# Forget logits formed group by group, attended values in another PSUM bank, turns placed apart, and five copies on ScalarE

## The chip, the cores and the metric

One Trainium2 chip, eight cores, one program on each and nothing exchanged between them. Seven cores hold the prompt (74 query rows each, called OWN, of a window of 512 key slots, WIN), the eighth the sample. The metric is the device time of the slowest core, in microseconds (us), median of several executions.

## The reference

One layer of a hybrid encoder trunk, in float32. What matters of it here:

```
mod = silu(c) @ w_ada + b_ada ; shift, scale, gate = split(mod, 3)
h = rmsnorm(x) * (1 + scale) + shift
z = h @ w_in      # q, k, v, f_logit, g_a, glu_in, g_b, m_a, m_b
logf = log_sigmoid(f_logit + b_f)         # 8 heads: 8 columns of w_in
attn = softmax(q k^T / sqrt(128) + (F_q - F_k)) v   # q, k rms-normed, F = cumsum(logf)
y_a = attn * silu(g_a)
u = glu(glu_in) ; cv = silu(layernorm(depthwise_conv31(u))) ; y_b = cv * silu(g_b)
x += gate * (W_out (sigmoid(m_a) * (W_oA y_a) + sigmoid(m_b) * (W_oB y_b)))
```

## The kernel before

**Weights.** They stream from HBM in pieces of 512 KB (448 KB for the first key pieces) through a ring of 12 slots (`w_raw`), in one order written out ahead (STREAM). SyncE (SP) issues a piece as soon as the slot 12 pieces back is used. ScalarE (ACT, L709) rounds a piece to `w_hi`, VectorE (DVE, L901) subtracts to get `w_lo`, up to seven pieces ahead of TensorE (PE), and PE multiplies three passes: hi by hi, lo by hi, hi by lo. PE therefore needs a piece landed, split by ACT, and split by DVE.

**Order.** A planner (`make_plan`) works out from rough durations at which piece n each engine does a small stage (a turn, a score, a softmax). On ACT the stages of step n come ahead of the split of the piece that is a lead ahead of n; on DVE and PE likewise. Every engine does its list strictly in order. `begins(us, n)` and `follows(us, n)` give the step so many us later.

**Phases, with the times of core 5.** (1) To 149 us: eight groups of modulation. In group g PE multiplies the conditioning vector by `w_ada` (L1247, into columns 0 to 255 of PSUM bank 7, called B_SS), DVE copies the rows out (`rows_out`, L948), PE turns them into columns (`mod_columns`, L1263), and ACT writes four parts of `x_t`, the modulated h of two 128-row blocks (L747; each part adds one to `h_ready`). ACT and DVE then split h into `h_hi` and `h_lo` (`hidden_low`, L941). In between PE multiplies the first seven banks of keys and values (`first_keys`, L1276). (2) To 163 us the last of these. (3) 163 to 170 us: the forget logits, 8 blocks of eight matmuls of 32x512 (L1298) over the whole bank B_SS. (4) To about 510 us: chunk pieces (q, ga, gl, gg, gb, L1451), key and value pieces (L1432), gate pieces on DVE (L914), and between them, for each head t of 8: k_square, k_sum (L1350, bank B_SS), k_root, k_norm, scores (L1369 to L1372, banks 4 to 6), score_max, exp (L844), turn of v (L1320, bank 3, called B_TURN), v_tok, turn_probs (L1379), copies to `p_t` (ACT L851, DVE L1130 and L1131), values (L1388, into bank B_AV = 6) and attend (DVE, y_a, L1139). The depthwise convolution of two halves runs on GpSimd (POOL, L679 and L685); each half starts when the turned u has been added into `ext` (DVE L1073, stage conv_in). `channel_sum` (PE L1329, bank B_SS) needs both halves. (5) Then pa, pb and out pieces (L1468, L1481).

**The waits around the change.** A key or value of a late head is formed in bank 2 (B_KV) and copied to `kv_raw` by ACT (`keep_kv`, L817); the next such piece's first matmul waits for that copy. Turns of q, u, gb and v share B_TURN, and each waits until the one before was read. Scores need banks 4 to 6, and one of them is B_AV:

```
B_KV, B_TURN, B_SC, B_SS = 2, 3, 4, 7
B_AV = B_SC + 2
...
    if t:
        pe.wait_ge(pt_ready, 3 * t)
        pe.wait_ge(attended, t)
```

## Time and profile before

| what | value |
|---|---|
| median of 3 runs (range) | 655.01 us (653.58 to 655.18) |
| the profiled execution | 660.6 us |
| its slowest core's span (core 5) | 658.9 us |
| spans of the other cores | 648.2 to 654.4 us |
| busy on core 5: PE, PEld, DVE, ACT, POOL | 91%, 61%, 72%, 55%, 26% |
| mean DMA rate on core 5 | 292 GB/s |

The profiled execution is longer than the median by 5.6 us; 1.7 us of its time lie outside the span. Shares are of the whole span; what bounds one stretch is read from that stretch. PEclk is the granted share of TensorE's full clock. In a timeline row, the bracket says how long the engine had been idle ahead of it, and what it waited for.

### The profile page before, as it was taken

The numbers are of one execution on the slowest core, as the hardware profiler recorded it, in microseconds if no ns is written. First come the engines' busy times: TensorE is split into PE (matmuls) and PEld (weight loads), VectorE is DVE, ScalarE is ACT, GpSimd is POOL, SyncE is SP. The second block draws the span as 40 slices with busy tenths as digits, with TensorE's granted clock in tenths as the row PEclk, the third lists the DMA queues.
The fourth block names the chain that finished last, engine by engine and source line by source line (L and its number), as shares of the span: only waits on it lengthen the run. The fifth ranks groups of instructions, "written<-read, shape, count | busy, mean of one in ns | idle before, by whom it ended". The sixth has DMA issues, their size and how long they took to land.

```text
span 658.9 us, 8482 instructions; the slowest of 8 cores (648.2 to 658.9 us)
## 1 busy us (share of the span) xinstructions
PE 601.9 (91%) x3138; PEld 400.2 (61%) x3138; DVE 471.9 (72%) x515; ACT 364.5 (55%) x443; POOL 172.2 (26%) x147
## 2 busy tenths in 40 slices
PE   5469999999999799889979999999989899799986
PEld 4136566667576577567747786776556556456553
DVE  3423343338477767778789877978889798998895
ACT  5323333338456645544654465665867986665663
POOL 2000000000000000089999202999980000200000
PEclk9659999999999899979979999999999999899999
DMA  8999999999799899969987898977998999999993
GB/s 239 307 333 310 328 328 320 332 322 314 236 285 305 254 277 272 314 205 263 282 301 218 281 338 255 321 263 232 310 315 281 334 340 312 340 332 309 338 332 112
DMA packets 56937, 192.53 MB, mean 292 GB/s; under 512 B 9966, under 2 KB 10350, under 8 KB 56383
## 3 DMA queue, kind: packets, MB, share of 16 engines
q1 hardware_dynamic: 56896, 191.99, 92.2%
q8 instruction: 25, 0.41, 0.3%
q14 instruction: 16, 0.13, 0.1%
HBM read 190.62 MB, written 1.34 MB: 291 GB/s over the span
## 4 chain that ended last, share of the span: by engine, by line
PE 45%; DMA 25%; POOL 12%; DVE 9%; ACT 4%; issue 3%; SPq 2%; POOLq 0%; ACTq 0%; DVEq 0%
DMA w_raw<-in_w 21%; PE ps L1451 14%; PE ps L1432 9%; POOL acc L685 6%; POOL taps L679 6%; PE ps L1276 6%; PE ps L1468 5%; DVE w_lo L901 5%; DMA x_t<-in_x 2%; ACT w_hi L709 2%; PE ps L1481 2%; PE ps L1372 2%; PE ps L1247 2%; DMA past_k<-in_past_k 1%; PE ps L1388 1%
## 5 line engine op out<-in xcount | busy, mean ns | idle before, releaser
L901 DVE TENSOR_TENSOR w_lo<-w_raw,w_hi 128x1024 fp32r<-128x1024 f32 (+1 forms) x242 | 317.3, 1341 | 102.0 <-ACT w_hi L709 100.9
L709 ACT ACTIVATE w_hi<-w_raw 128x1024 fp32r<-128x1024 f32 (+1 forms) x242 | 248.1, 1049 | 148.9 <-DMA w_raw<-in_w 100.9
L679 POOL TENSOR_TENSOR taps<-ext,conv_w 128x296 f32<-128x296 f32 x62 | 76.9, 1242 | 322.2 <-DVE ext L1073 317.7
L1451 PE MATMUL ps<-w_hi,h_hi 128*74 128x512 f32 (+1 forms) x288 | 115.4, 401 | 2.9 <-DVE w_lo L901 2.8
L1451 PE MATMUL ps<-w_lo,h_hi 128*74 128x512 f32 (+1 forms) x288 | 112.7, 391 | 0.0
L1451 PE MATMUL ps<-w_hi,h_lo 128*74 128x512 f32 (+1 forms) x288 | 112.6, 391 | 0.0
L685 POOL TENSOR_TENSOR acc<-taps,acc 128x296 f32<-128x296 f32 x58 | 85.0, 1465 | 0.0
L1432 PE MATMUL ps<-h_hi,w_hi 128*128 128x512 f32 x144 | 58.5, 407 | 3.6 <-ACT kv_raw L817 3.6
L1451 PEld LDWEIGHTS ps<-w_hi,h_hi 128*74 128x74 f32 (+1 forms) x288 | 42.7, 148 | 29.8 <-DVE w_lo L901 9.0
L1432 PE MATMUL ps<-h_lo,w_hi 128*128 128x512 f32 x144 | 57.6, 400 | 0.0
L1432 PE MATMUL ps<-h_hi,w_lo 128*128 128x512 f32 x144 | 57.3, 398 | 0.0
L1451 PEld LDWEIGHTS ps<-w_lo,h_hi 128*74 128x74 f32 (+1 forms) x288 | 42.7, 148 | 23.3
L1451 PEld LDWEIGHTS ps<-w_hi,h_lo 128*74 128x74 f32 (+1 forms) x288 | 42.8, 149 | 19.4
L1247 PE MATMUL ps<-w_raw,c_pad 128*32 128x256 f32 x512 | 40.2, 432 | 13.4 <-DMA w_raw<-in_w 12.1
L1276 PE MATMUL ps<-h_hi,w_hi 128*128 128x512 f32 x112 | 46.4, 415 | 0.0
L1276 PE MATMUL ps<-h_lo,w_hi 128*128 128x512 f32 x112 | 44.2, 395 | 0.0
L1276 PE MATMUL ps<-h_hi,w_lo 128*128 128x512 f32 x112 | 44.0, 393 | 0.0
L914 DVE SCALAR_TENSOR_TENSOR gate_acc<-w_raw,c_silu,gate_acc 128x1024 f32<-128x1024 f32 x30 | 41.9, 1396 | 0.0
L1247 PEld LDWEIGHTS ps<-w_raw,c_pad 128*32 128x32 f32 x512 | 13.9, 117 | 37.8 <-DMA w_raw<-in_w 25.2
L747 ACT ACTIVATE x_t<-x_t,shift_s,scale_c 128x448 f32<-128x448 f32 x16 | 12.1, 758 | 42.4 <-DVE scale_c L958 42.4
L1432 PEld LDWEIGHTS ps<-h_hi,w_hi 128*128 128x128 f32 x144 | 28.0, 194 | 10.1 <-issue 4.1
L1432 PEld LDWEIGHTS ps<-h_hi,w_lo 128*128 128x128 f32 x144 | 28.0, 195 | 6.1
(189 smaller groups left out, 734.5 us busy)
## 6 DMA issues: line engine op xcount, KB each, us to landing
...
```

Source lines behind the costliest of these rows:

```text
L679: pool.tensor_tensor(taps[:, w % 2], ext[:, four, w:w + OWN], conv_w[:, four, w:w + 1].broadcast_to([P, HC, OWN]), ALU.mult).then_inc(conv ...
L685: pool.tensor_tensor(acc[:] if w < W else cv[:, four], taps[:, (w - 1) % 2], acc[:] if w > 1 else conv_w[:, four, W:W + 1].broadcast_to([P ...
L709: act.activation(w_hi[:, s % PARTS, 0:w], w_raw[:, n % RING, 0:w], ACT.Copy).then_inc(hi_ready, 1)
L901: dve.tensor_tensor(w_lo[:, n % RING, 0:w], w_raw[:, n % RING, 0:w], w_hi[:, s % PARTS, 0:w].bitcast(F32), ALU.subtract).then_inc(lo_ready, 1)
L914: ins = dve.scalar_tensor_tensor(out=dst, in0=w_raw[:, n % RING], scalar=c_silu[:, k:k + 1], in1=dst, op0=ALU.mult, op1=ALU.add)
L1247: mm = pe.matmul(ps[TC * j:TC * (j + 1), B_SS, 0:2 * P], c_pad[:, CK * q + kk], w_raw[:, n % RING, 2 * P * j:2 * P * (j + 1)], start=(q == ...
L1276: mm = pe.matmul(ps[:, j], w[:, P * j:P * (j + 1)], x[:, k], start=(k == 0 and m == 0), stop=(k == KT - 1 and m == 2))
L1372: mm = pe.matmul(ps[0:OWN, b, 0:n], qn[:, t], past_k[:, at - WIN:at - WIN + n] if at else kn[:], start=False, stop=True)
L1432: mm = pe.matmul(ps[:, B_KV], w[:, P * kk:P * (kk + 1)], x[:, k], start=(k == 0 and m == 0), stop=(k == KT - 1 and m == 2))
L1451: mm = pe.matmul(ps[0:WIN - first, chunk_bank(name, c)], x[:, k, first:WIN], w[:, CW * kk:CW * (kk + 1)], start=(k == 0 and m == 0), stop= ...
L1468: mm = pe.matmul(ps[0:OWN, 2 * (j % 2) + b], x[:, k], w[:, CW * kk:CW * (kk + 1)], start=(k == 0 and m == 0), stop=(k == H - 1 and m == 2))
L1481: mm = pe.matmul(ps[0:OWN, B_F + j % 2], x[:, k], w[:, CW * kk:CW * (kk + 1)], start=(k == 0 and m == 0), stop=(k == KT - 1 and m == 2))
```

## The change

1. **Forget logits by group.** For groups 0 to 6, PE forms their part from float32 `x_t` at the start of group g+1 (four matmuls of 32x256, into columns 256 to 511 of B_SS), and DVE adds them up in `f_rows` (now 128x256). The last group's part is formed after the keys from `h_hi` and `h_lo` (eight matmuls of 32x256).
2. **Attended values in bank 7.** B_AV is B_SS. Scores of head t no longer wait until head t-1 was attended; values wait for it instead, and for the Ln that reads the key sums (`k_logged`); key sums wait for attended values.
3. **Turns apart.** Turn v(0) moves from step 102 to step 92. A turn of v no longer stands within 4.5 us of a chunk's turn: v(2) from step 134 to 136, v(6) from 190 to 192. With them `keep_kv(3, 1)` on ACT moves from behind exp(0) at step 104 to step 102, and k_sum(4) from step 138 to 137.
4. **Copies on ScalarE.** q_cols (2), the tail of the convolution (2), the second and third copy to `p_t` (8 each) and gate_row (4) go from DVE to ACT.

```diff
+F_COLS = WIN // 2
-B_AV = B_SC + 2
+B_AV = B_SS
-            at("dve", n + 1, "q_cols", c)
+            at("act", n + 1, "q_cols", c)
+            at("act", n + 2, "conv_tail", c)
-        n = max(begins(0, b), kept.get((t, 1), first), begins(5, d))
+        n = max(begins(0, b) if t else first + 12, kept.get((t, 1), first), begins(5, d))
+        for m in chunk_turns:
+            if m <= n < follows(4.5, m):
+                n = follows(4.5, m)
-        at("act", n + 1, "probs_first", t)
-        at("dve", n + 1, "probs_second", t)
+        at("act", n + 1, "turned_probs", t)
+        at("dve", n + 1, "probs_inverse", t)
-        at("dve", n + 1, "gate_row", j)
+        at("act", n + 1, "gate_row", j)
...
+                if k // 2 < GROUPS - 1:
+                    dve.wait_ge(f_used, k // 2 + 1)
                 dve.tensor_tensor(h_lo[:, k], x_t[:, k], h_hi[:, k].bitcast(F32), ALU.subtract).then_inc(h_lo_ready, 1)
...
+                if g == 1:
+                    dve.tensor_copy(f_rows[:], ps[:, B_SS, F_COLS:WIN]).then_inc(f_added, 1)
+                if g > 1:
+                    dve.wait_ge(f_added, g - 1)
+                    dve.tensor_tensor(f_rows[:], f_rows[:], ps[:, B_SS, F_COLS:WIN], ALU.add).then_inc(f_added, 1)
                 dve.tensor_copy(mod_rows[:, g % 2], ps[:, B_SS, 0:2 * P]).then_inc(rows_ready, 1)
...
+            def forget(g, at, parts):
+                for m, x in enumerate(parts):
+                    for odd in range(2):
+                        for half in range(2):
+                            j = 2 * odd + half
+                            mm = pe.matmul(ps[TC * j:TC * (j + 1), B_SS, at:at + F_COLS], wf[:, 2 * g + odd],
+                                           x[:, 2 * g + odd, F_COLS * half:F_COLS * (half + 1)].bitcast(F32),
+                                           start=(m == 0), stop=(m == len(parts) - 1))
+                return mm
             for g in range(GROUPS):
                 if g > 1:
                     first_keys(2 * g - 3, range(KV0))
+                if g:
+                    pe.wait_ge(wf_ready, 1)
+                    pe.wait_ge(h_ready, 4 * g)
+                    forget(g - 1, F_COLS, (x_t,)).then_inc(f_used, 1)
...
-            strips = P // TC
-            for k0 in range(0, KT, strips):
-                for m, x in enumerate((h_hi, h_lo)):
-                    for j in range(strips):
-                        mm = pe.matmul(ps[TC * j:TC * (j + 1), B_SS], wf[:, k0 + j], x[:, k0 + j].bitcast(F32),
-                                       start=(k0 == 0 and m == 0), stop=(k0 == KT - strips and m == 1))
-            mm.then_inc(f_done, 1)
+            forget(GROUPS - 1, 0, (h_hi, h_lo)).then_inc(f_done, 1)
...
             def channel_sum():
+                pe.wait_ge(attended, H)
...
# k_sum(t)
-                        pe.wait_ge(root_ready, t)
+                        pe.wait_ge(k_logged, t)
+                    if VALUES_BEFORE_SUM[t]:
+                        pe.wait_ge(attended, VALUES_BEFORE_SUM[t])
# scores(t)
-                        pe.wait_ge(attended, t)
# values(t)
+                    pe.wait_ge(k_logged, SUMS_BEFORE_VALUES[t])
+                    if t:
+                        pe.wait_ge(attended, t)
```

The order of the instructions shows it at three places. First PE at the end of the first keys. Before:

```order
L1276 MATMUL ps<-h_hi,w_lo 128x512
L1298 MATMUL ps<-h_hi,wf 32x512 x4
L1298 MATMUL ps<-h_lo,wf 32x512 x4
L1298 MATMUL ps<-h_hi,wf 32x512 x4
L1298 MATMUL ps<-h_lo,wf 32x512 x4
```

There are four pairs of such rows, then the first chunk piece. After, at the same place:

```order
L1292 MATMUL ps<-h_lo,w_hi 128x512
L1292 MATMUL ps<-h_hi,w_lo 128x512
L1302 MATMUL ps<-h_hi,wf 32x256 x4
L1302 MATMUL ps<-h_lo,wf 32x256 x4
L1481 MATMUL ps<-w_hi,h_hi 74x512
L1481 MATMUL ps<-w_hi,h_lo 74x512
```

And after, PE at the start of a group (before, the row L1302 is not there):

```order
L1292 MATMUL ps<-h_hi,w_lo 128x512
L1302 MATMUL ps<-x_t,wf 32x256 x4
L1263 MATMUL ps<-w_raw,c_pad 32x256 x24
L1292 MATMUL ps<-h_hi,w_hi 128x512
L1292 MATMUL ps<-h_lo,w_hi 128x512
```

Two blocks of four matmuls stay behind the keys, of half the columns; one block of four from `x_t` has come to the head of each of seven groups.

Second, ACT around the copy of the value of head 3 out of bank 2 (L817 before, L838 after) and the first exp (L844, L865). Before:

```order
L793 ACTIVATE z_sig<-ps 74x512
L709 ACTIVATE w_hi<-w_raw 128x1024 x3
L828 ACTIVATE sq<-kv_raw 128x512
L829 ACTIVATE sq_hi<-kv_raw 128x512
L700 ACT_TABLE_LOAD
L844 ACTIVATE probs,stat_sum<-ps,stat_neg 74x1088
L817 ACTIVATE kv_raw<-ps 128x512
L709 ACTIVATE w_hi<-w_raw 128x1024 x4
L851 ACTIVATE p_t<-ps 128x444
```

After:

```order
L814 ACTIVATE z_sig<-ps 74x512
L719 ACTIVATE w_hi<-w_raw 128x1024 x2
L838 ACTIVATE kv_raw<-ps 128x512
L719 ACTIVATE w_hi<-w_raw 128x1024
L849 ACTIVATE sq<-kv_raw 128x512
L850 ACTIVATE sq_hi<-kv_raw 128x512
L710 ACT_TABLE_LOAD
L865 ACTIVATE probs,stat_sum<-ps,stat_neg 74x1088
L719 ACTIVATE w_hi<-w_raw 128x1024 x4
L873 ACTIVATE p_t<-ps 128x444
L874 ACTIVATE p_t<-ps 128x148
L875 ACTIVATE p_t<-ps 64x74
```

The copy out of bank 2 now stands ahead of the exp, and the three copies to `p_t` stand together.

Third, PE around the turn of u of the first half (L1325 before, L1350 after) and that of v of head 2 (L1320, L1345). Before:

```order
L1451 MATMUL ps<-w_lo,h_hi 74x512
L1325 MATMUL ps<-ident,nat 128x104 x4
L1451 MATMUL ps<-w_hi,h_hi 74x512
L1451 MATMUL ps<-w_hi,h_lo 74x512
...
L1320 MATMUL ps<-ident,kv_raw 128x128 x4
L1432 MATMUL ps<-h_hi,w_hi 128x512
```

After:

```order
L1350 MATMUL ps<-ident,nat 128x104 x4
L1481 MATMUL ps<-w_hi,h_hi 74x512
...
L1462 MATMUL ps<-h_hi,w_hi 128x512
...
L1345 MATMUL ps<-ident,kv_raw 128x128 x4
L1481 MATMUL ps<-w_hi,h_hi 74x512
...
L1406 MATMUL ps<-ident,probs 128x74 x8
L1406 MATMUL ps<-ident,probs 64x74
L1378 MATMUL ps<-sq_hi,ones_r 128x512
```

The 24 matmuls of a whole key piece (L1462) now stand between the two turns; the turn of v is followed by one chunk piece, then by the turn of the probabilities, and k_sum(4) comes straight behind that.

## Rows read from the trace of the kernel before

**Rows 1.** Spans and granted clock of two cores.
```profile
core 5: 658.9 us, clock 0.962
core 6: 654.4 us, clock 0.971
```

**Rows 2.** Core 5 by stretch: us, busy PE, PEld, DVE, ACT, POOL; clock, DMA share, GB/s.
```profile
168.00:182.00 14.00, 14.00 (x78) 8.49 (x71) 7.60 (x9) 8.21 (x12) 0.00 (x0) 1.00 0.70 214
182.00:280.00 98.00, 92.48 (x443) 67.09 (x441) 73.92 (x87) 54.47 (x68) 0.00 (x0) 0.98 0.96 284
280.00:404.00 124.00, 116.88 (x559) 85.79 (x560) 101.67 (x104) 65.38 (x77) 81.62 (x62) 0.94 0.87 266
404.00:510.00 106.00, 102.44 (x490) 68.36 (x489) 92.54 (x79) 69.64 (x81) 81.78 (x62) 1.00 0.90 288
510.00:620.00 110.00, 104.05 (x446) 62.49 (x445) 98.07 (x94) 80.15 (x89) 4.53 (x1) 0.98 1.01 329
```

**Rows 3.** Forget logits in the chain of core 5; below, PE's timeline in the last group.
```profile
162.88 7.00 PE ps L1298 x64
...
145.16 0.64 PE L1247 MATMUL ps<-w_raw,c_pad 128*32 128x256 f32 x8 [0.75 <-DMA w_raw<-in_w]
145.72 0.50 PE L1276 MATMUL ps<-h_hi,w_hi 128*128 128x512 f32 x1
```

**Rows 4.** Core 5 near 219 us: timelines of PE and ACT, then two rows of the chain.
```profile
219.76 0.73 PE L1432 MATMUL ps<-h_hi,w_hi 128*128 128x512 f32 x1 [3.64 <-ACT kv_raw L817]
...
217.88 1.16 ACT L844 ACTIVATE probs<-ps,stat_neg 74x1088 f32<-74x1088 f32 x1
...
219.76 7.31 PE ps L1432 x24
...
233.61 5.44 PE ps L1432 x24
```

**Rows 5.** Core 5 near 282 us: PE's timeline, then the chain.
```profile
282.53 1.11 PE L1320 MATMUL ps<-ident,kv_raw 128*128 128x128 f32 x4 [3.27 <-DVEq L1075]
...
283.64 7.60 PE ps L1432 x24
```

**Rows 6.** Core 5 near 341 us: PE's timeline, then the chain at two heads.
```profile
341.38 1.16 PE L1369 MATMUL ps<-g_rows,sel 128*74 128x512 f32 x3 [4.59 <-DVE y_a L1139]
...
308.86 1.86 PE ps L1372 x6
...
342.86 3.52 PE ps L1372 x6
```

**Rows 7.** The same three places in PE's timeline on core 6.
```profile
221.08 0.76 PE L1432 MATMUL ps<-h_hi,w_hi 128*128 128x512 f32 x1 [2.53 <-ACT kv_raw L817]
...
282.37 1.12 PE L1320 MATMUL ps<-ident,kv_raw 128*128 128x128 f32 x4 [3.25 <-DVEq L1075]
...
337.98 0.70 PE L1369 MATMUL ps<-g_rows,sel 128*74 128x512 f32 x3 [2.47 <-DVE y_a L1139]
```

**Rows 8.** Second half of the convolution: the chain of core 5, GpSimd.
```profile
407.09 1.33 POOL taps L679 x2
...
410.70 1.55 POOL taps L679
...
490.46 0.84 POOL cv L685
```

**Rows 9.** Groups of DVE instructions, shapes apart: busy, mean ns, idle before.
```profile
L1130 DVE COPY p_t<-ps 128x148 f32<-128x148 f32 x8 | 2.3, 288 | 0.6 <-PE ps L1379 0.6
...
L948 DVE COPY mod_rows<-ps 128x256 f32<-128x256 f32 x8 | 3.4, 423 | 7.4 <-PE ps L1247 7.4
```

**Rows 10.** Modulation phase: the page's group of PE; the timeline of ACT; of PE.
```profile
L1247 PE MATMUL ps<-w_raw,c_pad 128*32 128x256 f32 x512 | 40.2, 432 | 13.4 <-DMA w_raw<-in_w 12.1
...
135.67 0.43 ACT L747 ACTIVATE x_t<-x_t,shift_c,scale_c 128x64 f32<-128x64 f32 x1
...
137.27 2.37 PE L1247 MATMUL ps<-w_raw,c_pad 128*32 128x256 f32 x40
```

More of the change, by code:

```diff
@@ L224, in make_plan @@
     kept = {}
+    chunk_turns = sorted(n for n, said in stages["pe"].items() for s in said if s[0] == "turn")
     def keep(h, v, n):
@@ L332 @@
 CHUNKS = [u[1:3] for u in STREAM if u[0] == "chunk" and u[3] == 0]
+SUMMED = [s for n in range(STEPS) for s in PLAN["pe"].get(n, []) if s[0] in ("k_sum", "values")]
+VALUES_BEFORE_SUM = [len([s for s in SUMMED[:SUMMED.index(("k_sum", t))] if s[0] == "values"]) for t in range(H)]
+SUMS_BEFORE_VALUES = [len([s for s in SUMMED[:SUMMED.index(("values", t))] if s[0] == "k_sum"]) for t in range(H)]
 TURNED = [s[1:] for n in range(STEPS) for s in PLAN["pe"].get(n, []) if s[0] == "turn"]
@@ L461, in build @@
         mask_in = place("mask_in", [P, KEYS], pr_at)
-        f_rows = place("f_rows", [P, WIN], pr_at)
+        f_rows = place("f_rows", [P, F_COLS], pr_at)
         pt_at = room(4 * KEY_T * OWN)
@@ L785, in stage @@
                     act.activation(q_sum[:], q_sum[:], ACT.Exp, scale=-0.5).then_inc(q_rooted, 1)
+                if what == "q_cols":
+                    c, = arg
+                    act.wait_ge(turned, turn_done("q", c))
+                    act.wait_ge(qgs_ready, 1)
+                    act.activation(qn[:, HC * c:HC * (c + 1)].rearrange("p h q -> p (h q)"), ps[:, B_TURN, 0:HC * OWN], ACT.Identity, scale=q_gs[:]).then_inc(qn_ready, 1)
+                    act.wait_ge(qn_ready, c + 1)
+                    act.sem_inc(turn_read, 1)
+                if what == "conv_tail":
+                    c, = arg
+                    act.wait_ge(u_ready, c + 1)
+                    act.activation(tail[:, HC * c:HC * (c + 1)], ext[:, HC * c:HC * (c + 1), EXT - PADW:EXT], ACT.Copy).then_inc(tail_ready, 1)
                 if what == "sigmoid":
@@ L845, in stage @@
                                    bias=stat_neg[0:OWN], accum_out=stat_sum[0:OWN]).then_inc(exp_done, 1)
-                if what == "probs_first":
+                if what == "turned_probs":
                     t, = arg
@@ L850, in stage @@
                         act.wait_ge(av_done, t)
+                    full = KEY_T - 7
                     act.activation(p_t[:, 0:6].rearrange("p j q -> p (j q)"), ps[:, B_SC, 0:6 * OWN], ACT.Copy).then_inc(pt_ready, 1)
+                    act.activation(p_t[:, 6:6 + full].rearrange("p j q -> p (j q)"), ps[:, B_SC + 1, 0:full * OWN], ACT.Copy).then_inc(pt_ready, 1)
+                    act.activation(p_t[0:LAST_T, KEY_T - 1], ps[0:LAST_T, B_SC + 1, full * OWN:(full + 1) * OWN], ACT.Copy).then_inc(pt_ready, 1)
                 if what == "attended_high":
@@ L874, in stage @@
                     act.activation(yb_hi[:], cv[:], ACT.Copy).then_inc(yb_hi_ready, 1)
+                if what == "gate_row":
+                    c, = arg
+                    act.wait_ge(gate_summed, c + 1)
+                    act.activation(gate_row[:, CW * c:CW * (c + 1)], ps[0:OWN, B_F + c % 2], ACT.Copy).then_inc(gate_ready, 1)
                 if what == "merged_high":
@@ L974, in _ @@
                     dve.wait_ge(masks_ready, 4)
-                    dve.tensor_reduce(pick_f[:], ident[:].rearrange("p (j h) -> p h j", j=P // TC)[:, 0:H], AX.X, ALU.add).then_inc(picked, 1)
+                    dve.tensor_reduce(pick_f[:], ident[:].rearrange("p (odd half h) -> p half h odd", odd=2, half=2)[:, :, 0:H], AX.X, ALU.add).then_inc(picked, 1)
                     dve.wait_ge(g_hi_ready, 1)
@@ L1002, in _ @@
             dve.wait_ge(f_done, 1)
-            dve.tensor_copy(f_rows[:], ps[:, B_SS]).then_inc(f_rows_ready, 1)
+            dve.wait_ge(f_added, GROUPS - 1)
+            dve.tensor_tensor(f_rows[:], f_rows[:], ps[:, B_SS, 0:F_COLS], ALU.add).then_inc(f_rows_ready, 1)
             def stage(what, *arg):
@@ L1075, in stage @@
                     dve.sem_inc(turn_read, 1)
-                    dve.tensor_copy(tail[:, HC * c:HC * (c + 1)], ext[:, HC * c:HC * (c + 1), EXT - PADW:EXT]).then_inc(tail_ready, 1)
                 if what == "conv_gate":
@@ L1119, in stage @@
                                       ALU.add).then_inc(turn_read, 1)
-                if what == "probs_second":
+                if what == "probs_inverse":
                     t, = arg
@@ L1125, in stage @@
                     dve.reciprocal(stat_inv[0:OWN], stat_sum[0:OWN]).then_inc(inv_ready, 1)
-                    dve.wait_ge(tr_done, t + 1)
-                    if t:
-                        dve.wait_ge(av_done, t)
-                    full = KEY_T - 7
-                    dve.tensor_copy(p_t[:, 6:6 + full].rearrange("p j q -> p (j q)"), ps[:, B_SC + 1, 0:full * OWN]).then_inc(pt_ready, 1)
-                    dve.tensor_copy(p_t[0:LAST_T, KEY_T - 1], ps[0:LAST_T, B_SC + 1, full * OWN:(full + 1) * OWN]).then_inc(pt_ready, 1)
                 if what == "attend":
@@ L1312, in turn @@
                     for st in range(ST):
-                        mm = pe.matmul(ps[:, B_TURN, H * st:H * (st + 1)], f_rows[:, P * st:P * (st + 1)], pick_f[:], start=True, stop=True)
+                        mm = pe.matmul(ps[:, B_TURN, H * st:H * (st + 1)], f_rows[:, P * (st % 2):P * (st % 2 + 1)], pick_f[:, st // 2], start=True, stop=True)
                 elif what == "v":
```

15 lines of the change are left out of this document (2 added, 13 removed).

## The prediction, made before the run

> **What bounds the kernel now.** I read the spans of the cores first [rows 1]: the profiled execution (660.6 us) is set by core 5 with 658.9 us, and core 6 is next with 654.4. Core 5 also has the lowest granted clock, so part of its lead is something that the others may not share. 660.6 less 658.9 leaves 1.7 us outside the span. The median of the three runs, 655.0, is 5.6 under the profiled time and close to core 6's 654.4, so I work the sum on both cores and give the forecast by core 6.
>
> Then the table by stretch [rows 2]. From 510 us on the DMA share is 1.01 at 329 GB/s: there the stream of weights is the bound, and nothing in this change makes it shorter. From 182 to 510 us PE is busy 94 to 97% of the time, with DMA at 0.87 to 0.96 and DVE at 75 to 87%: PE is the bound, and time is lost where it stands still. In that part a stall is paid in full, and once more by the clock, which is granted at half for some time after it. In the modulation phase PE waits for pieces: its group of L1247 has 13.4 us of idle time, 12.1 of it released by the DMA [rows 10].
>
> The timelines show the stalls of PE between 170 and 500 us. There are three over 2 us, at about the same places on cores 5 and 6: near 219 us it waits for ACT's copy of a value out of bank 2 [rows 4]; near 282 for DVE to read bank 3 [rows 5]; near 341 for the attended rows of head 3 [rows 6]; core 6 has them with 2.53, 3.25 and 2.47 us [rows 7]. Later come two small ones, and the second, ahead of the channel sum, waits for the convolution: its second half begins on POOL at 407.09 and ends at 490.46 + 0.84 = 491.30, 84.2 us later [rows 8].
>
> **The forget logits.** Removed after the keys: 64 matmuls in 7.00 us [rows 3]. In their place come eight of half the columns. The nearest row is the eight of L1247, same output of 32x256, that take 145.72 - 145.16 = 0.56 us to the next matmul [rows 3]. So PE is spared 6.4 us there. Not all of it reaches the end. During those 7 us PE used no piece, the ring filled, and afterwards the DMA was partly idle: from 168 to 182 us its share is 0.70, so 0.30 x 14 = 4.2 us of its time were unused [rows 2]. If PE leaves 6.4 us earlier it finds only as many pieces more as the DMA can bring in that slack, and behind it comes a stretch with a share of 0.96. I count 4.0 us; the bounds are 3 (some of the slack is latency between used slot and next issue) and 6.4 (the ring, 12 slots deep, lends the rest).
>
> Added ahead: four matmuls of 32x256 in each of seven groups, 0.28 us by half of the 0.56, so 2.0 us in all; and on DVE one add of 128x256 a group, for which the nearest row is the copy of the same shape, 0.42 us [rows 9]. The cover of PE's 2.0 us is the waiting for the DMA, 12.1 us of it at L1247, about 1.5 a group [rows 10]. Without the cover they would cost 2.0, with the DVE add, which lies on the path from rows to columns, 7 x 0.42 = 2.9 more. New is the wait for `h_ready`: queued behind it on PE is the whole next group. The last part of `x_t` is written at 135.67 + 0.43 = 136.10, and PE reaches the place at 137.27, when its next group starts [rows 10]: 1.2 us of slack, of which the add takes 0.42. On DVE `hidden_low` now waits until PE has formed the logits; queued behind it are the splits of the next pieces. That moves them by some 1.5 us, where DVE is mostly idle, and PE needs h_lo only later in the group. I take 0 for all of this, and 4.9 as the bound.
>
> **Stall at 219 us.** Before, `keep_kv(3, 1)` stands on ACT behind the exp of head 0, which starts at 217.88 and takes 1.16; PE had waited 3.64 us for it [rows 4]. After, the copy is issued ahead of the exp, of a table load and of two stages. It reads a bank that PE finished at the end of step 101 and stands at step 102, so it is done as soon as ACT comes to it. Its place in `kv_raw` is free by then because turn v(0), with its v_tok of DVE, has moved ten steps earlier; both wait there for a bank and for past values, issued long ahead, and no stage of the queue of SP moves. What is late next is the exp, by one copy, and with it the turn of the probabilities, which is planned four pieces later. After the stall the key piece of 24 matmuls took 7.31 us against 5.44 for an undisturbed one [rows 4]. Gain on core 5: 3.64 + 1.87 = 5.5. On core 6: 2.53 + 1.87 = 4.4, with the loss of the clock taken over from core 5.
>
> **Stall at 282 us.** The turn of v(2) must wait until DVE's conv_in has read bank 3, and conv_in stands behind splits. After, a key piece stands between (5.4 us of PE), more than the 3.27 waited. The turn itself took 1.11 us for four, at half the clock; at full clock I count 0.55. The piece behind took 7.60 against 5.44 [rows 4, 5]. Gain: 3.27 + 0.55 + 2.16 = 6.0 on either core (3.25 on core 6). What is late next is v_tok(2), at step 137 instead of 135; its values stand at 143, so 0. Key sum (4), drawn ahead to 137, waits for attended values of head 1 only, seven pieces old; 0.
>
> **Stall at 341 us.** Scores of head 4 waited 4.59 us for head 3's attend on DVE, as they shared bank 6. After, they no longer wait for it. The values of head 4 do, 12 pieces later. What could be late next is the softmax of head 4 on DVE, which has the same queue that made attend late; nothing on PE needs it before the turn of the probabilities six pieces on. Gain on core 5: 4.59, and at the clock 1.16 - 0.58 for the first three matmuls (half clock, halved) and 3.52 - 1.86 for six others [rows 6], so 6.8. On core 6 the gap is 2.47 and the row behind it, 0.70 us, shows no such loss [rows 7]: 2.5.
>
> **Later.** A small stall ahead of v(6) goes too, but it counts for nothing: the convolution starts from conv_in, not from that turn, and its 84.2 us [rows 8] are longer than PE's work up to the channel sum. PE arrives there earlier by what it gained and waits that much longer. I expect that gap to double to nearly 3 us, at which the clock may fall; by the 1.87 us after 219 this costs 0 to 1.9, and I take 1.0.
>
> **Copies to ScalarE.** In the middle part ACT is busy 53 to 66% and DVE 75 to 87% [rows 2]. Two copies a head leave DVE, the larger 0.29 us [rows 9], some 4 us over eight heads with the smaller; on ACT three copies stand in a row ahead of the next split. PE waits for neither of them in the timelines but at stalls priced above. 0, with 2 either way. For this part one rule speaks against a gain. The convolution's products take 1.33 / 2 = 0.67 us when POOL runs them in its first microseconds and 1.55 soon after [rows 8], so something shares with them. A rule of the Trainium skill bears on whether a copy that leaves DVE relieves POOL ("SBUF — State Buffer", section "SBUF: two separate sides"): the port pair that DVE and GpSimd share is an exclusive lock, and a DVE instruction takes it against one of GpSimd that reads SBUF when it has two SBUF inputs or runs in a two-port mode. By it the copies to `p_t`, whose only source is PSUM, leave POOL's 84.2 us as they are and the sum stands, where counting each copy as time won for POOL would take off what rival 2 says; the rows so far show that the products slow down, and not beside which instruction.
>
> **Sum.** Core 5: 4.0 + 5.5 + 6.0 + 6.8 = 22.3, to 636.6. Core 6: 4.0 + 4.4 + 6.0 + 2.5 = 16.9, to 637.5. Both less the loss at the channel sum, 1.0, and 0.5 for POOL and DVE colliding over a longer share of PE's work: 639.0 on core 6. With 1.7 outside the span 640.7; from the median, 655.0 - 16.9 + 1.5 = 639.6. I say **640**.
>
> A check by the DMA, which must bring the same bytes in less time. Unused on core 5: 4.2 us to 182, 0.04 x 98 = 3.9 to 280, 0.13 x 124 = 16.1 to 404, 0.10 x 106 = 10.6 to 510 [rows 2]. Asked for by 280 are 4.0 + 5.5 = 9.5 against 8.1; by 404 they are 22.3 against 24.2; by 510 the same against 34.8. It is enough but for 1.4 us near 280, which the ring can lend.
>
> **Rivals.**
> 1. *The DMA or the splits take part of it.* The check just made leaves nothing to spare by 280 and 2 us by 404; and after it DVE would be busy 101.7 of 124 - 12.8 = 111.2 us, 91% [rows 2]. Queued work of DVE (a gate piece, a split, attend) then arrives late at PE in short waits. If a third to two thirds of 16.9 is lost, 645 to 651. For it: 0.96 of share from 182 to 280, only 284 GB/s. Against: the 12 slots. Chance 0.24.
> 2. *The convolution gets shorter.* If every copy that leaves DVE frees POOL for as long, POOL's end comes 1 to 4 us earlier, and with the wait at the channel sum its clock loss of 1.0 goes too. With the ends of the other terms, that gives 633 to 638. Against: rows of copies from PSUM only. Chance 0.07.
> 3. *Slower: the modulation phase gets longer.* Per group PE's rows, the add on DVE, the columns, `x_t` and the wait for `h_ready` form a loop. It has 1.2 us of slack and about 1.5 of waiting for the DMA, 2.7 together, against 0.28 + 0.42 = 0.7 of added work. To eat the gain of 15.4 us, seven groups must lose 2.2 us each, so the loop must grow by 4.9. It would if `hidden_low`'s new wait on DVE put the next group's `scale_c`, and so its `x_t`, behind PE's own start. At 5.8 us of growth the time is 655 + 7 x 0.9 = 661. Chance 0.05.
> 4. *No effect:* the four gains are used up by the tail, which is DMA-bound. It would need DMA to be the bound before 510 too, where 34.8 us are unused. About 655. Chance 0.03.
>
> **How the numbers follow.** My forecast has 0.61: 640, own range 635 to 645 (from 3 and 6.4 for the logits, 0 to 1.9 and 0 to 2 for the small costs, and the 5.6 us between the profiled execution and the median). With the rivals the range is 633 to 650, which leaves out the end of rival 1 and rivals 3 and 4, under 2 in 10. Faster by over 0.3% (2 us, about what a measurement can tell): 0.61 + 0.24 + 0.07 = 0.92, less 0.01 for the weak end of rival 1, so 0.91. Within 0.3%: 0.03. Slower: the rest, 0.06.
>
> **What the profile after would show.** Right, step by step: two rows of four logit matmuls, under 0.6 us, ahead of the first chunk piece; that piece 6 us earlier and a DMA share over 0.85 in the 14 us behind; no idle time over 1 us with kv_raw as releaser; none ahead of v(2) nor ahead of the scores of head 4; key pieces of 24 matmuls at 5.4 to 5.5 us everywhere between 180 and 400; the convolution within 1 us of 84.2; a gap of 2 to 4 us ahead of the channel sum; and 510 us, where the share becomes 1, about 16 us earlier. Wrong: PE idle for DVE's `w_lo` in many small pieces (rival 1); a start of the first chunk piece less than 3 us earlier, with idle time released by `x_t` (rival 3); a convolution under 82 us (rival 2). I would also be wrong if the chunk stretch has another wait just behind those removed, of bank 7 for instance, where key sums and attended values now take turns.

## The result and the profile after

| | before | changed |
|---|---|---|
| median of 4 runs (range) | 655.1 us (653.58 to 661.18) | 638.23 us (636.94 to 639.1) |
| ratio, 95% interval | | 0.9748 (0.9717 to 0.978) |
| profiled execution, slowest span | 660.6, 658.9 us | 639.1, 637.4 us (core 1) |
| busy on that core: PE, DVE, ACT, POOL | 91, 72, 55, 26% | 93, 74, 58, 29% |

By the medians the change took off 16.9 us; 640 was forecast. On a second chip the changed kernel ran at 637.32 us and the one before at 654.17, ratio 0.9761 (0.9723 to 0.9798). Below, 0.9755 stands for the changed kernel on any chip (the mean of the two), and a difference of ratios is made into us by 655. Runs in which one die was slowed are left out of all ratios.

First the spans: core 5, the slowest before [rows 1], is no longer apart, and all cores lie within 7.3 us.

```profile
core 1: 637.4 us, clock 0.976
...
core 5: 632.5 us, clock 0.983
core 6: 632.2 us, clock 0.980
```

Busy time by stretch on core 1 (the columns of [rows 2]; the stretches are those of before, moved by what each part gained):

```profile
161.00:175.00 14.00, 12.41 (x70) 7.66 (x64) 9.10 (x13) 9.63 (x15) 0.00 (x0) 1.00 0.99 330
...
174.00:272.00 98.00, 98.00 (x478) 72.14 (x476) 75.26 (x85) 59.54 (x77) 2.09 (x4) 1.00 0.98 302
272.00:390.00 118.00, 117.45 (x594) 86.93 (x593) 111.08 (x98) 69.42 (x94) 99.44 (x68) 1.00 0.98 299
390.00:494.00 104.00, 99.39 (x460) 65.07 (x458) 89.71 (x72) 72.28 (x90) 74.07 (x54) 0.98 0.91 283
494.00:600.00 106.00, 100.53 (x422) 59.59 (x423) 92.83 (x86) 75.77 (x81) 4.54 (x1) 0.97 1.00 330
```

Read PE against its stretch and then the clock: from 174 to 390 us PE stands still for 0.55 us in 216, at full clock, where the kernel before lost 5.5 and 7.1 us and clock besides [rows 2]. The DMA share behind the logits rose from 0.70 to 0.99: the slack of which 4.0 us were counted is used up. DVE is at 94% from 272 to 390, and on this core PE waits for it only those 0.55 us, ahead of the key sum of head 4.

PE's timeline at the end of the keys, and its next stop. The logits take 161.85 - 160.84 = 1.0 us, where 7.00 stood [rows 3], and not the 0.56 forecast. The program has eight matmuls there, and the trace shows two rows of x8: it keeps two records for each of these float32 matmuls. The row x8 of [rows 3] from which the price came was four matmuls, not eight, and the 64 of L1298 were 32: eight blocks of four.

```profile
160.84 0.64 PE L1302 MATMUL ps<-h_hi,wf 128*32 128x256 f32 x8
161.30 0.61 PE L1302 MATMUL ps<-h_lo,wf 128*32 128x256 f32 x8
161.85 0.45 PE L1481 MATMUL ps<-w_hi,h_hi 128*74 128x512 f32 x1
...
170.03 0.50 PE L1378 MATMUL ps<-sq_hi,ones_r 128*128 128x512 f32 x1 [1.59 <-DVE sq_lo L1118]
```

The wait of 1.59 us at 170.03 is new. The chain leads it back to a landing: PE now runs ahead of the stream here.

```profile
155.14 11.56 DMA w_raw<-in_w
166.72 1.07 ACT w_hi L719
167.81 1.23 DVE w_lo L929
...
210.12 5.45 PE ps L1462 x24
```

The key piece in the last row is the one that took 7.31 us [rows 4]; that of the 7.60 us [rows 5] now stands ahead of turn v(2) and takes 5.45. In the changed kernel all key pieces between 180 and 390 us take 5.4 to 5.7 us, on every core.

The key sum of head 4, drawn ahead to step 137 and counted at 0, does cost something. It waits for its squares, which DVE splits (`sq_lo`), for 0.55 us or more on four of the eight cores. It is worst on core 3, at half clock behind it, and there the stage up to the scores of head 4 takes 57.0 us against 53.3 to 54.3 on the others:

```profile
277.56 0.52 PE L1378 MATMUL ps<-sq_hi,ones_r 128*128 128x512 f32 x1 [1.98 <-DVE sq_lo L1118]
```

In the convolution and at the channel sum (chain, then PE's timeline), the second half runs from 382.00 to 465.45 + 0.82 = 466.27, that is 84.3 us against 84.2 [rows 8], and PE's wait has grown from 1.37 to 2.89 us, with matmuls at half clock behind it (first row: core 5 of the kernel before; the rest: core 1 of the changed one):

```profile
492.56 0.44 PE L1329 MATMUL ps<-ch_sum,ones 128*128 128x74 f32 x2 [1.37 <-DVE ch_sum L1149]
...
382.00 1.34 POOL taps L689 x2
...
465.45 0.82 POOL cv L695
...
467.52 0.55 PE L1355 MATMUL ps<-ch_sum,ones 128*128 128x74 f32 x2 [2.89 <-DVE ch_sum L1169]
467.81 0.69 PE L1481 MATMUL ps<-w_hi,h_hi 128*74 128x512 f32 x1
468.30 0.63 PE L1481 MATMUL ps<-w_hi,h_lo 128*74 128x512 f32 x1
```

From the start of the channel sum to the start of the ninth matmul behind it, 3.70 us pass (467.52 to 471.22), where the kernel before took 2.14: the clock cost 1.56 us.

A product (L689) on POOL takes 1.55 us while DVE splits (L929, two SBUF inputs), and 0.69 while DVE stands idle and waits for the convolution:

```profile
460.44 1.55 POOL L689 TENSOR_TENSOR taps<-ext,conv_w 128x296 f32<-128x296 f32 x1
463.84 0.69 POOL L689 TENSOR_TENSOR taps<-ext,conv_w 128x296 f32<-128x296 f32 x1
...
466.29 1.18 DVE L1169 TENSOR_REDUCE ch_sum<-cv 128x74 f32<-128x592 f32 x1 [3.21 <-POOL cv L695]
```

The moved copies cost ScalarE what they cost DVE [rows 9], and `f_rows` the time of the copy beside it. `hidden_low` waits 32.7 us for PE in seven groups, and PE has no wait for `h_lo`. In the first group PE now waits 3.8 us for `x_t`, on every core and in every kernel that has this part; the kernel before waited there for a landing instead, and PE's waiting for the DMA at the modulation fell from 12.1 [rows 10] to 7.9 us:

```profile
PE ps L1302 <- ACT x_t L757: 3.8, 1, 3.8
...
L874 ACT ACTIVATE p_t<-ps 128x148 f32<-128x148 f32 x8 | 2.3, 283 | 0.0
...
L971 DVE TENSOR_TENSOR h_lo<-x_t,h_hi 128x512 fp32r<-128x512 f32 x16 | 11.0, 688 | 35.1 <-PE ps L1302 32.7 <-ACT h_hi L759 2.4
...
L982 DVE TENSOR_TENSOR f_rows<-f_rows,ps 128x256 f32<-128x256 f32 x6 | 2.5, 421 | 2.9 <-PE ps L1263 2.8
```

### The profile page after: what moved, and what is told of

Its sections match the earlier page's. It is cut to its first block, busy times and chain, and to the rows that moved or that the text cites. A ratio compares the mean times of both kernels' runs of the same rounds, so it can differ in the third digit from the quotient of the medians.

```text
span 637.4 us, 8524 instructions; the slowest of 8 cores (630.1 to 637.4 us)
## 1 busy us (share of the span) xinstructions
PE 593.2 (93%) x3146; PEld 398.9 (63%) x3146; DVE 473.8 (74%) x498; ACT 369.2 (58%) x467; POOL 184.5 (29%) x147
## 4 chain that ended last, share of the span: by engine, by line
PE 52%; DMA 24%; POOL 13%; DVE 5%; ACT 3%; SPq 2%; issue 1%; POOLq 0%; ACTq 0%; DVEq 0%
DMA w_raw<-in_w 20%; PE ps L1481 19%; PE ps L1462 11%; POOL acc L695 7%; POOL taps L689 6%; PE ps L1498 5%; PE ps L1292 5%; DVE w_lo L929 2%; DMA x_t<-in_x 2%; PE ps L1511 2%; PE ps L1399 2%; PE ps L1418 2%; PE ps L1263 2%; ACT w_hi L719 2%; DMA past_k<-in_past_k 1%
## 5 line engine op out<-in xcount | busy, mean ns | idle before, releaser
L929 DVE TENSOR_TENSOR w_lo<-w_raw,w_hi 128x1024 fp32r<-128x1024 f32 (+1 forms) x242 | 320.7, 1354 | 72.5 <-ACT w_hi L719 71.8
L719 ACT ACTIVATE w_hi<-w_raw 128x1024 fp32r<-128x1024 f32 (+1 forms) x242 | 248.1, 1048 | 131.2 <-DMA w_raw<-in_w 86.9
L689 POOL TENSOR_TENSOR taps<-ext,conv_w 128x296 f32<-128x296 f32 x62 | 80.4, 1298 | 285.0 <-DVE ext L1100 280.5
L695 POOL TENSOR_TENSOR acc<-taps,acc 128x296 f32<-128x296 f32 x58 | 93.7, 1616 | 0.0
L1462 PE MATMUL ps<-h_hi,w_hi 128*128 128x512 f32 x144 | 56.6, 393 | 0.0
L1462 PE MATMUL ps<-h_hi,w_lo 128*128 128x512 f32 x144 | 56.2, 390 | 0.0
L1462 PE MATMUL ps<-h_lo,w_hi 128*128 128x512 f32 x144 | 56.0, 389 | 0.0
L1292 PE MATMUL ps<-h_hi,w_hi 128*128 128x512 f32 x112 | 46.0, 411 | 0.0
L942 DVE SCALAR_TENSOR_TENSOR gate_acc<-w_raw,c_silu,gate_acc 128x1024 f32<-128x1024 f32 x30 | 45.1, 1503 | 0.0
L1263 PE MATMUL ps<-w_raw,c_pad 128*32 128x256 f32 x512 | 37.7, 423 | 8.0 <-DMA w_raw<-in_w 7.9
L1292 PE MATMUL ps<-h_lo,w_hi 128*128 128x512 f32 x112 | 43.7, 390 | 0.0
L757 ACT ACTIVATE x_t<-x_t,shift_s,scale_c 128x448 f32<-128x448 f32 x16 | 12.1, 754 | 44.8 <-DVE scale_c L993 44.8
L971 DVE TENSOR_TENSOR h_lo<-x_t,h_hi 128x512 fp32r<-128x512 f32 x16 | 11.0, 688 | 35.1 <-PE ps L1302 32.7
L1263 PEld LDWEIGHTS ps<-w_raw,c_pad 128*32 128x32 f32 x512 | 15.6, 118 | 28.8 <-DMA w_raw<-in_w 16.4
L1462 PEld LDWEIGHTS ps<-h_hi,w_hi 128*128 128x128 f32 x144 | 27.0, 188 | 5.9
```

The source lines that it names most:

```text
L689: pool.tensor_tensor(taps[:, w % 2], ext[:, four, w:w + OWN], conv_w[:, four, w:w + 1].broadcast_to([P, HC, OWN]), ALU.mult).then_inc(conv ...
L695: pool.tensor_tensor(acc[:] if w < W else cv[:, four], taps[:, (w - 1) % 2], acc[:] if w > 1 else conv_w[:, four, W:W + 1].broadcast_to([P ...
L719: act.activation(w_hi[:, s % PARTS, 0:w], w_raw[:, n % RING, 0:w], ACT.Copy).then_inc(hi_ready, 1)
L929: dve.tensor_tensor(w_lo[:, n % RING, 0:w], w_raw[:, n % RING, 0:w], w_hi[:, s % PARTS, 0:w].bitcast(F32), ALU.subtract).then_inc(lo_ready, 1)
L942: ins = dve.scalar_tensor_tensor(out=dst, in0=w_raw[:, n % RING], scalar=c_silu[:, k:k + 1], in1=dst, op0=ALU.mult, op1=ALU.add)
L1263: mm = pe.matmul(ps[TC * j:TC * (j + 1), B_SS, 0:2 * P], c_pad[:, CK * q + kk], w_raw[:, n % RING, 2 * P * j:2 * P * (j + 1)], start=(q == ...
```

## The experiments

Each part was undone in the changed kernel and, but for two, done alone in the kernel before. To see where a kernel gains, PE's work is cut at places that all of them share; each number is the median over the eight cores of the time between two starts in PE's timeline (us). The last column is the median span less the median start of the channel sum:

| kernel | to first chunk | to scores 0 | to turn u(0) | to scores 4 | to turn u(1) | to channel sum | to end |
|---|---|---|---|---|---|---|---|
| before | 170.8 | 37.4 | 67.4 | 60.9 | 60.4 | 89.0 | 164.6 |
| forget_alone | 164.4 | 39.1 | 66.9 | 61.2 | 60.8 | 89.0 | 164.9 |
| turns_alone | 168.4 | 37.9 | 63.7 | 58.0 | 60.8 | 89.1 | 165.9 |
| bank_alone | 171.0 | 37.4 | 66.5 | 58.3 | 60.1 | 89.0 | 166.3 |
| no_forget | 167.9 | 37.9 | 62.9 | 53.5 | 60.1 | 88.8 | 165.3 |
| turns_back | 161.4 | 39.4 | 64.3 | 58.2 | 60.1 | 89.0 | 165.1 |
| v0_back | 164.9 | 39.0 | 67.9 | 53.9 | 60.1 | 88.8 | 167.5 |
| bank_back | 161.2 | 39.7 | 63.3 | 57.8 | 60.1 | 88.8 | 164.7 |
| copies_back | 161.8 | 39.4 | 62.9 | 53.4 | 60.1 | 89.0 | 165.1 |
| forget_four | 165.9 | 38.5 | 63.3 | 54.6 | 60.1 | 88.8 | 166.4 |
| changed | 162.2 | 39.1 | 63.1 | 54.0 | 60.1 | 88.8 | 167.0 |
| changed, again | 162.3 | 39.4 | 63.0 | 53.4 | 60.1 | 88.8 | 166.0 |
| sum_later | 162.9 | 39.4 | 63.1 | 53.7 | 60.1 | 91.6 | 160.4 |

The first column differs by some 3 us between chips; no_forget, turns_back, bank_back and copies_back share one, turns_alone, the changed kernel again and sum_later another, forget_alone, bank_alone, v0_back and forget_four a third; before and changed are those of the first measurement. The changed kernel itself did not run on the first and the third of these chips, so there a difference from it rests on 0.9755. On the first, copies_back (below) can stand in for it: against its two runs no_forget, turns_back and bank_back are 4.9, 5.8 and 7.7 us longer, where the ratios give 5.0, 6.3 and 7.8.

**no_forget.** In the changed kernel the whole of the old block after the keys, no block in the groups:

```diff
-                    forget(g - 1, F_COLS, (x_t,)).then_inc(f_used, 1)
...
-            forget(GROUPS - 1, 0, (h_hi, h_lo)).then_inc(f_done, 1)
+            for k0 in range(0, KT, strips):
+                for m, x in enumerate((h_hi, h_lo)):
```

> The changed kernel with the forget logits as before (64 matmuls of 32x512 after the keys), all else as changed. Theory 1 (PE is spared 6.4 us, of which the DMA's slack behind lets 4.0 through): 638.2 + 4.0 = 642, the first chunk piece 6 to 7 us later than in the changed kernel, and a DMA share near 0.70 in the 14 us behind the logits. Rival (the stretch behind is set by the DMA alone, so an earlier PE finds nothing to do): within 1 us of 638. Rival (everything is passed on): 644 to 645.

Measured 640.23 us, ratio 0.9831 (0.9808 to 0.9855): 0.0076 over the changed kernel, 5.0 us. Chain and stretch on core 0:

```profile
161.37 7.00 PE ps L1305 x64
```

```profile
167.00:181.00 14.00, 14.00 (x76) 8.61 (x69) 8.44 (x10) 8.47 (x13) 0.00 (x0) 1.00 0.73 215
```

The chunk piece starts 6.5 us later than in its three neighbours on the chip (167.9 against 161.2 to 161.8), the next stage gives 1.5 of it back, and at the turn of u(0) it is 3.3 to 4.7 us late (268.8 against 264.1 to 265.5, the last with a stall of its own). The first rival is out. Against the second, that all of the 6.4 us is passed on, the total of 5.0 us is too uncertain to decide; the 1.5 us given back in the next stage speak for theory 1.

**turns_back.** The placement of v as before:

```diff
-        n = max(begins(0, b) if t else first + 12, kept.get((t, 1), first), begins(5, d))
-        for m in chunk_turns:
-            if m <= n < follows(4.5, m):
-                n = follows(4.5, m)
+        n = max(begins(0, b), kept.get((t, 1), first), begins(5, d))
```

> The changed kernel with the turns of v where they were (v(0) at step 102, v(2) and v(6) right behind the turn of u), with what follows from it in the order. Theory 1 (each stall is paid in full and again by the clock, 4.4 for v(0) and 6.0 for v(2)): 638.2 + 10.4 = 648.6, with PE idle 2 to 3.6 us for the copy out of bank 2 and 3.3 us ahead of v(2). Rival (the DMA would have held PE there anyway): under 644, with the same idle times but less waiting for splits behind them.

Measured 641.15 us, ratio 0.9851 (0.982 to 0.9881): 0.0096 over, 6.3 us, not 10.4. On core 1 PE waits ahead of v(2) as before, but the clock is back sooner, 6.45 us for the key piece where 7.60 stood [rows 5]: 3.25 + 0.67 + 1.0 = 4.9 us for the stall, near the 58.2 - 53.4 = 4.8 of the table. Timeline, then chain:

```profile
269.22 1.11 PE L1342 MATMUL ps<-ident,kv_raw 128*128 128x128 f32 x4 [3.25 <-DVEq L1099]
```

```profile
270.33 6.45 PE ps L1459 x24
```

On core 2, behind the same wait, the key piece took 5.48 us, and on core 4 7.71:

```profile
272.89 5.48 PE ps L1459 x24
```

The first stall was short here, 0.74 to 1.71 us on the eight cores, with no loss of clock (core 3):

```profile
209.66 0.47 PE L1459 MATMUL ps<-h_hi,w_hi 128*128 128x512 f32 x1 [0.75 <-ACT kv_raw L835]
```

**v0_back.** Only the first line of that edit undone, and so only the first stall:

```diff
-        n = max(begins(0, b) if t else first + 12, kept.get((t, 1), first), begins(5, d))
+        n = max(begins(0, b), kept.get((t, 1), first), begins(5, d))
```

> The changed kernel with the turn of v(0) at step 102 again, and with it the copy out of bank 2 behind the first exp; v(2) and v(6) stay apart. Both placements undone cost about 6 us of 10.4 forecast. If the first stall is the one that was counted too high (4.4 forecast; with both undone it showed 1.5 to 1.7 us of idle time and no slower clock behind it): 1 to 2 us above the changed kernel. If it is the second: 4 to 5 us above it.

Ratio 0.9809 (0.9762 to 0.9857), from three runs of 644.73 to 649.74 us: 0.0054 over, 3.5 us. The wait for the copy is 2.23 to 4.15 us on all cores, and on core 3 the key piece behind it took 8.47 us:

```profile
215.91 0.76 PE L1462 MATMUL ps<-h_hi,w_hi 128*128 128x512 f32 x1 [4.15 <-ACT kv_raw L838]
```

```profile
215.29 0.49 ACT kv_raw L838
...
215.91 8.47 PE ps L1462 x24
```

The stage to u(0) is 67.9 us against 63.3 in forget_four on the same chip: 4.6, what was forecast (4.4). The first case of the expectation, that this stall had been counted too high, is out. Up to this place the order in turns_back is the same, on another chip, and its stall (0.74 to 1.71 us) is shorter. Why is open.

**bank_back.** Attended values in bank 6, with the waits of before:

```diff
-B_AV = B_SS
+B_AV = B_SC + 2
...
                         pe.wait_ge(pt_ready, 3 * t)
+                        pe.wait_ge(attended, t)
```

> The changed kernel with attended values in bank 6 again, so that scores of a head wait for the attend of the head before. Theory 1: the wait ahead of the scores of head 4 returns, 2.5 us as on core 6 of the kernel before, to 6.8 with the clock as on core 5: 641 to 645, and slower heads behind it the same. Rival (that wait came only from the delay which the stall at 282 us gave to DVE's queue, and is gone with it): within 1 us of 638, no idle time over 1 us released by y_a.

Measured 643.11 us, ratio 0.9874 (0.9842 to 0.9905): 0.0119 over, 7.8 us. The stall is there without the one at 282 us, so it did not hang on it. Core 1, timeline:

```profile
293.77 0.98 PE L1394 MATMUL ps<-g_rows,sel 128*74 128x512 f32 x3 [2.68 <-DVE y_a L1159]
294.57 0.51 PE L1395 MATMUL ps<-causal,ident 74*74 74x74 f32 x2
294.87 1.92 PE L1397 MATMUL ps<-kn,qn 128*74 128x512 f32 x2
```

It stands ahead of the scores of head 3 here, on all eight cores (1.98 to 2.68 us), and six of them wait again, for 0.7 to 3.1 us, ahead of the scores of another head. DVE had two gate pieces and four splits in its queue ahead of attend.

**copies_back.** The five kinds of copies on DVE again (two lines of many):

```diff
-            at("act", n + 1, "q_cols", c)
+            at("dve", n + 1, "q_cols", c)
...
-                    act.activation(p_t[:, 6:6 + full]...)
+                    dve.tensor_copy(p_t[:, 6:6 + full]...)
```

> The changed kernel with the q columns, the tail, the second and third copy to p_t and gate_row on DVE again. Theory 1 (neither engine is waited for in those places): within 2 us of 638, the second half of the convolution still 84.3 to 84.6 us. Rival (DVE is the second bound while GpSimd is active, 0.5 us a head plus 0.7 for the tail): 641 to 643, with PE waiting for DVE's splits between 280 and 390 us. Rival (copies on DVE hold up GpSimd): the second half of the convolution over 86 us.

Two runs count, 634.57 and 636.18 us, against 651.03 for the median of before: 0.976, the ratio of the changed kernel. Two runs are no interval; copies_sum, below, gives one.

**after_again and turns_alone.** The changed kernel itself; and the kernel before with the whole placement of v.

> The changed kernel itself, unedited, as the yardstick for the other kernels on this chip. If chips differ only by a constant factor, 0.975 of the kernel before. The undone parts so far cost 2 to 5 us each against the changed kernel's 638.2 of the first measurement; theory 1 needs this one below them all but the one with the copies back, by 3 to 8 us; if it stands level with them (640 to 641), those parts were worth nothing each by itself.

> The kernel before with the turns of v placed as in the changed kernel, and nothing else of the change. If the parts add up (undone from the changed kernel the turns cost about 3 us): about 3 us under the kernel before. If the stalls at 219 and 282 us are paid in full and by the clock, as forecast: 10 us under it. If part of what they give is lost at the wait ahead of the scores of head 4, which stays in here: 5 to 7 us, and that wait is then longer than 2.5 us.

The first is at 637.32 us, 0.9761. turns_alone: 648.90 us, 0.9919 (0.9896 to 0.9942), 5.3 us. As the third case said, the wait for the attended rows took some, but not where it was expected: it stands ahead of the scores of head 3, 1.86 to 2.65 us on all eight cores, and is under 0.9 us ahead of head 4's. The stage to scores 4 gains 2.9 us with the turns alone, 2.6 with the bank alone, and 6.9 to 7.5 with both.

**sum_later and copies_sum.** Channel tiles and what follows, three pieces later; in the second also the copies back on DVE.

```diff
-    n = where["chunk", "ma", 1, 5]
+    n = where["chunk", "ma", 1, 5] + 3
     at("dve", n, "channel_tiles", 0)
```

> The changed kernel with the channel tiles and the channel sum three pieces later (4 us of PE), so that the convolution is over when PE and DVE come to it. Theory 1 (the wait of 2.9 us at the channel sum and the half clock behind it are paid): 2 to 5 us under the changed kernel. Rival (the stream of weights, with a share of 1 from 490 us on, sets the end anyway): within 1 us of it, with the gap of 2.9 us gone.

> The changed kernel with the five kinds of copies on DVE again and the channel sum three pieces later. With the copies on DVE alone two of its runs were at 634.6 and 636.2 where the others of that chip were at 640 to 644. If the copies on ScalarE cost time: 3 us or more under the changed kernel and under the one with the later sum alone. If they are neutral: equal to the one with the later sum alone, within 1.5 us.

sum_later: 634.76 us (634.54 to 634.97), 0.9707 (0.969 to 0.9723), by the medians 2.6 us under the changed kernel beside it (3.5 by the ratios). copies_sum: 634.57, 0.9702 (0.9681 to 0.9723), the same. The gap is gone, and in the 8 us around it clock and DMA share are what they were not in the changed kernel (first fence: sum_later, core 0; second: changed, core 1):

```profile
471.12 0.44 PE L1355 MATMUL ps<-ch_sum,ones 128*128 128x74 f32 x2 [0.19 <-DVE ch_sum L1169]
...
466.00:474.00 8.00, 7.12 (x32) 4.29 (x31) 7.96 (x7) 5.90 (x7) 3.63 (x3) 1.00 1.02 319
```

```profile
467.00:475.00 8.00, 7.48 (x27) 4.75 (x28) 7.97 (x10) 2.71 (x4) 0.00 (x0) 0.79 0.51 141
```

So the stall at the channel sum is paid although the DMA is the bound right behind it: while PE stands and then runs at half clock, slots stay taken, and the DMA loses half of those 8 us. SyncE waits there for PE's use of a slot, up to 5.7 us at a time (changed kernel, core 1, 459 to 480 us):

```profile
SPq L572 <- PE ps L1481: 19.0, 11, 5.7
```

The later sum also fills DVE's idle 3.2 us with splits, and the second half of the convolution then takes 86.9 to 87.2 us in both kernels; nothing waits for it there. Which part of the 2.6 us is the idle time and which the clock, no run separates. These two kernels are the fastest of all.

**forget_alone and bank_alone.** Each part alone in the kernel before.

> The kernel before with the forget logits formed by group, and nothing else of the change. Undone from the changed kernel they cost 0.8% (0.9831 against 0.9755 of the kernel before), about 5 us. If the parts add up: 4 to 5 us under the kernel before, the first chunk piece 6 us earlier, 4 of them left when the first half of the convolution starts. If a later wait (for attended values, 338 us) takes some of it back: under 3 us.

> The kernel before with attended values in bank 7, and nothing else of the change. Forecast for this part: 2.5 us on core 6 and 6.8 on core 5. Undone from the changed kernel it cost 1.2%, 7 to 8 us. If the parts add up: 7 to 8 us under the kernel before; if that wait only sets the slowest of eight cores (it differs most from core to core), the slowest span falls more than the median span of the cores.

forget_alone: 0.993 (0.9907 to 0.9953), 4.6 us; the chunk piece is 6.6 us earlier than in bank_alone on the same chip (164.4, 171.0), and 3.8 are left at u(0). bank_alone: 0.9897 (0.9869 to 0.9925), 6.7 us, while the median span of its cores fell from 652.8 to 648.2, 4.6 us: that wait weighs most on the slowest core, but the median core also gains more than the 2.5 forecast. The kernel before shows the spread, 4.59 us on core 5 [rows 6] and 0.83 on core 3:

```profile
333.75 0.69 PE L1369 MATMUL ps<-g_rows,sel 128*74 128x512 f32 x3 [0.83 <-DVE y_a L1139]
```

**forget_four.** The added work of the modulation phase, four times:

```diff
-                    forget(g - 1, F_COLS, (x_t,)).then_inc(f_used, 1)
+                    for again in range(4):
+                        mm = forget(g - 1, F_COLS, (x_t,))
+                    mm.then_inc(f_used, 1)
```

> The changed kernel with each of the seven forget blocks of the modulation phase done four times over (each pass starts its sums afresh, so only time is added): 7 x 12 more matmuls of 32x256, about 0.8 us of PE a group. If the DMA covers the modulation phase, as forecast (1.2 us of slack and 1.5 us of waiting a group): within 1 us of the changed kernel. If the loop of a group has no slack left: 6 us slower, with the first chunk piece 6 us later.

Ratio 0.977 (0.974 to 0.9801), 1.0 us over the changed kernel. A block of four matmuls stands 0.46 us ahead of what follows it in the changed kernel, and four of them 1.75 us here (PE's timelines, core 0), so 1.3 us were added a group and 9.0 in all, more than expected for the reason given above:

```profile
105.74 0.64 PE L1302 MATMUL ps<-x_t,wf 128*32 128x256 f32 x8
106.20 2.13 PE L1263 MATMUL ps<-w_raw,c_pad 128*32 128x256 f32 x36
```

```profile
106.92 1.93 PE L1302 MATMUL ps<-x_t,wf 128*32 128x256 f32 x32
108.67 2.77 PE L1263 MATMUL ps<-w_raw,c_pad 128*32 128x256 f32 x48
```

The chunk piece starts at 165.9, only 1.0 to 1.5 us later than in v0_back and forget_alone on the same chip. The rest went into PE's idle time, by stretch on core 0 of forget_alone and then of forget_four:

```profile
24.00:60.00 36.00, 25.33 (x180) 13.66 (x180) 10.59 (x23) 10.35 (x17) 0.00 (x0) 0.73 0.98 315
60.00:100.00 40.00, 38.40 (x321) 25.77 (x319) 16.09 (x29) 13.54 (x21) 0.00 (x0) 1.00 1.00 321
100.00:145.00 45.00, 43.93 (x345) 30.02 (x346) 17.06 (x35) 14.66 (x23) 0.00 (x0) 1.00 1.01 326
```

```profile
24.00:60.00 36.00, 28.53 (x232) 15.87 (x234) 10.51 (x23) 12.57 (x20) 0.00 (x0) 0.75 1.00 318
60.00:100.00 40.00, 40.00 (x383) 26.98 (x376) 16.55 (x31) 11.45 (x17) 0.00 (x0) 1.00 1.00 324
100.00:145.00 45.00, 45.00 (x404) 31.61 (x403) 16.62 (x34) 15.19 (x24) 0.00 (x0) 1.00 1.00 324
```

Idle were 10.7, 1.6 and 1.1 us, and are 7.5, 0 and 0: 5.9 us of cover, now used up from 60 us on, at a DMA share of 0.98 to 1.01. With the 1.0 to 1.5 us that came through, some 2 of the 9.0 us are not accounted for by these rows.

## Why the forecast held, and which of its steps did not

| part | forecast, core 6 | undone | alone |
|---|---|---|---|
| forget logits | 4.0 | 5.0 | 4.6 |
| v(0) and the copy out of bank 2 | 4.4 | 3.5 | |
| all turns | 10.4 | 6.3 | 5.3 |
| bank | 2.5 | 7.8 | 6.7 |
| copies | 0 | about 0 | |
| sum | 16.9 | 19.1 | 16.6 |
| the whole change | | 16.1 by the ratios, 16.9 by the medians | |

Each entry is uncertain by 2 to 3 us either way. With that, the parts add up to the whole, both ways.

**Forget logits.** Right in mechanism: 6.5 us earlier at the first chunk piece, 1.5 of it lost to the stream at once, about 4 left. The small block behind the keys cost 1.0 us, not 0.56, and that of a group 0.46, not 0.28, from a row of the timeline read as eight matmuls where it was four.

**Cover of the modulation phase.** Right, although the added work was 7 x 0.46 = 3.2 us of PE and not 2.0. The slack of 1.2 us at `h_ready`, read in the last group, is not there in the first one: PE waits 3.8 us for `x_t`. That wait too falls into time in which PE would have waited for the DMA. The rival of a longer phase is out: with 9 us more, the phase is longer by 1.0 to 1.5.

**Stall at 219 us.** Right within its interval, where the stall exists; on one chip it was much smaller.

**Stall at 282 us.** Oversized: 6.0 was forecast for either core from core 5's row of 7.60, the longest of the eight. Core 6 of the same trace, whose sum gave the forecast, has 6.49, which makes 3.25 + 0.67 + 1.05 = 5.0:

```profile
283.49 6.49 PE ps L1432 x24
```

In turns_back the stall cost 4.9 us on core 1. In turns_alone the stage gained only 2.9, since a wait for the attended rows took its place.

**Key sum of head 4.** Counted at 0 because it needs attended values of head 1 only. That wait never showed, but one for its squares did, up to 1.98 us (core 3).

**Stall at 341 us.** Undersized, the step that failed: I took core 6's 2.5 us, as the slowest core after core 5, with no loss of clock. But the time is that of the slowest core of each execution, and this wait varies most (0.83 to 4.59 us in one execution), so any core can be the one that has it long. Nor is it one wait: with the turns apart it returns ahead of the scores of head 3, on every core. It was worth 6.7 to 7.8 us, near the 6.8 of core 5, and 4.6 on the median core. Two errors, +4 to +5 in the turns and -4 to -5 here, cancelled: that 638 lies so near 640 is in part luck.

**Channel sum.** The gap came as forecast (2.89 us), and from the cause named: it is 2.83 to 2.91 us on every core of each kernel in which v(6) stands apart and the sum is not later, and 1.32 to 1.40 in all others. The clock behind it cost 1.56 us, within the 0 to 1.9 allowed, where 1.0 was taken. The 2.6 of sum_later is not the price of this step, as it also takes away the 1.37 us that stood there before.

**Copies and GpSimd.** 0 and 0: the second half of the convolution is 84.1 to 84.7 us in every kernel but the two with the later sum, with the copies on either engine. The products slow down beside DVE's splits, 1.55 against 0.69 us. The trace agrees on both with the rule of the Trainium skill ("SBUF — State Buffer", section "SBUF: two separate sides") that the prediction names: copies from PSUM did not change POOL's time, and a split has two SBUF inputs. The tail, SBUF to SBUF, falls in the first microseconds of the convolution and would show by at most its own 0.7 us, which these runs cannot tell.

**The DMA takes part of it.** In small: 1.5 us behind the logits, with the new wait at 170 us. From 174 to 390 us of core 1 the stream just suffices at a share of 0.98.
